# Three more 1 MB buffers for the weights of a decoder block's last stages, and the final norm's row loaded later

**Profile.** The page is one execution under the profiler, slowest core; times in us unless marked ns, Lnnn a source line. Parts: engine busy times, 40 slices in busy tenths (PEclk is TensorE's granted clock), DMA queues, the critical chain, the costliest instruction groups (busy, mean ns, idle before and its releaser), DMA issues.

```text
span 472.5 us, 5543 instructions; the slowest of 8 cores (464.1 to 472.5 us)
## 1 busy us (share of the span) xinstructions
PE 402.9 (85%) x2107; PEld 307.3 (65%) x2107; DVE 331.5 (70%) x484; ACT 253.8 (54%) x348; POOL 90.0 (19%) x73
## 2 busy tenths in 40 slices
PE   0483699999999999987999876689596999998984
PEld 0360488678876767865777775556375888886853
DVE  0482557996899999209899915773674988987884
ACT  3871445768520302179666436562544868776671
POOL 1001300000366660447688000000000000000000
PEclk9988599999999999999899998879888999999988
DMA  8999815746026745547440499229956599999951
GB/s 211 331 337 313 283 29 171 199 51 116 20 90 202 260 162 162 194 156 263 144 150 2 141 313 328 108 91 322 344 157 245 198 331 337 339 313 344 322 216 44
DMA packets 24568, 98.53 MB, mean 209 GB/s; under 512 B 1899, under 2 KB 6102, under 8 KB 18398
## 3 DMA queue, kind: packets, MB, share of 16 engines
q1 hardware_dynamic: 24542, 98.19, 64.0%
HBM read 96.09 MB, written 2.10 MB: 208 GB/s over the span
## 4 chain that ended last, share of the span: by engine, by line
PE 65%; DMA 12%; DVE 10%; ACT 6%; issue 4%; SPq 1%; DVEq 0%; ACTq 0%
PE pp L889 17%; PE pp L891 16%; PE pp L890 16%; DMA region<-in_w_ffn_down 5%; PE pp L884 3%; DMA region<-in_w_ada 2%; DMA region<-in_x 2%; ACT rounded L447 2%; DMA region<-in_w_out 2%; DVE rounded L455 2%; PE pp L1038 2%; PE pp L1115 1%; PE pp L1131 1%; PE pp L1151 1%; DVE region L1561 1%
## 5 line engine op out<-in xcount | busy, mean ns | idle before, releaser
L889 PE MATMUL pp<-rounded,rounded 128*128 128x512 f32 (+2 forms) x404 | 164.6, 408 | 16.5 <-DVE rounded L1609 4.2
L455 DVE TENSOR_TENSOR rounded<-region,rounded 128x1024 fp32r<-128x1024 f32 (+1 forms) x110 | 132.6, 1252 | 37.2 <-ACT rounded L447 36.9
L891 PE MATMUL pp<-rounded,rounded 128*128 128x512 f32 (+2 forms) x404 | 158.2, 391 | 0.0
L890 PE MATMUL pp<-rounded,rounded 128*128 128x512 f32 (+2 forms) x404 | 158.1, 391 | 0.0
L447 ACT ACTIVATE rounded<-region 128x1024 fp32r<-128x1024 f32 (+1 forms) x118 | 115.7, 1023 | 63.2 <-PE pp L891 28.7
L889 PEld LDWEIGHTS pp<-rounded,rounded 128*128 128x128 f32 x404 | 78.3, 194 | 45.9 <-issue 18.9
L890 PEld LDWEIGHTS pp<-rounded,rounded 128*128 128x128 f32 x404 | 78.6, 195 | 15.7 <-issue 1.4
L891 PEld LDWEIGHTS pp<-rounded,rounded 128*128 128x128 f32 x404 | 78.0, 193 | 16.0
L884 PE MATMUL pp<-ident,region 128*128 128x128 f32 x178 | 30.0, 325 | 18.8 <-ACT region L795 6.3
L884 PEld LDWEIGHTS pp<-ident,region 128*128 128x128 f32 x178 | 24.8, 168 | 27.0 <-issue 9.6
L1460 DVE TENSOR_SCALAR_CACHE_REDUCE region<-region,ss 128x1024 bf16<-128x1024 f32 x32 | 40.9, 1278 | 1.1
(11 more groups left out here) (234 smaller groups left out, 480.1 us busy)
## 6 DMA issues: line engine op xcount, KB each, us to landing
region<-in_w_ada SPq DMA_DIRECT2D x24, 1024.0 KB, 11.8
region<-in_w_in SPq DMA_DIRECT2D x17, 1024.0 KB, 5.6
region<-in_w_gate_up SPq DMA_DIRECT2D x16, 1024.0 KB, 8.1
region<-in_w_ffn_down SPq DMA_DIRECT2D x11, 1024.0 KB, 12.2
region<-in_w_gate_up SPq DMA_DIRECT2D x8, 768.0 KB, 7.9
region<-in_x SPq DMA_DIRECT2D x9, 512.0 KB, 9.6
region<-in_w_out SPq DMA_DIRECT2D x4, 1024.0 KB, 9.9
region<-in_w_branch_rec SPq DMA_DIRECT2D x2, 1024.0 KB, 8.9
```

Source lines behind the costliest of these rows:

```text
L455: engine.tensor_tensor(p["lo"], p["raw"], p["hi"].bitcast(F32), ALU.subtract).then_inc(lo_dve if name == "dve" else lo_pool, 1)
L889: pe.matmul(out, ah, bh, start=start, stop=False)
L890: pe.matmul(out, ah, bl, start=False, stop=False)
L891: return pe.matmul(out, al, bh, start=False, stop=stop)
```

**Old kernel.**

| | us |
|---|---|
| three runs of the kernel | 474.33, 474.94, 491.51 (median 474.94) |
| the profiled execution | 474.26 |
| span of its slowest core (core 0) | 472.5 |
| span of the other cores | 464.1 to 472.3 |
| PE busy on core 0 | 402.9 (85%) |
| DVE busy | 331.5 (70%) |
| ACT busy | 253.8 (54%) |
| transfers of the core | 98.53 MB, mean 209 GB/s |

**Computes.**

```
y_attn = attn @ w_branch_attn[layer]
...
y_rec = rec @ w_branch_rec[layer]
g_attn, g_rec = jnp.split(jax.nn.sigmoid(gates), 2, axis=-1)
mixed = (g_attn * y_attn + g_rec * y_rec) @ w_out[layer]
x = x + g1 * mixed
h2 = rmsnorm(x, norm2_w[layer]) * (1.0 + sc2) + sh2
ffn = (jax.nn.silu(h2 @ w_ffn_gate[layer]) * (h2 @ w_ffn_up[layer])) @ w_ffn_down[layer]
x = x + g2 * ffn
return rmsnorm(x, final_norm_w)
```

**Patch.** Three more slots. E0 lies where the attention's turned probabilities stood (free once weighing is done: `pv_full` 4), R0 where gates stood (free once mixing is done: `mix_ready` 2), A3 where the output product's left-hand side stood (free when the output product is done: `ring_used` of the first 16 pieces). wo2 goes to E0, wo3 to B0; from g0 on the chunks go round nine slots, so that chunk i waits for chunk i-9. The final norm's row is issued after d3, without a wait of its own.

```diff
+    offsets["E0"] = O_X + 3 * SLOT
...
     splits = 0
+    LAST_SLOTS = ["B0", "B1", "B2", "B3", "B4", "B5", "E0", "B0"]
+    NINE = ["B1", "B2", "B3", "R0", "B4", "B5", "E0", "B0", "A3"]
+    LAST_SLOTS += [NINE[i % 9] for i in range(len(last) - 8)]
+    FIRST_PIECES = len(pieces)
+    tenant["E0"], tenant["R0"], tenant["A3"] = (pv_full, 4), (mix_ready, 2), (ring_used, FIRST_PIECES + 16)
     for i, (name, dims, src) in enumerate(last):
-        chunk(name, f"B{i % 6}", dims, src, [dims[0] * dims[1] // 2] * 2, SECOND_RING, ("dve",))
+        chunk(name, LAST_SLOTS[i], dims, src, [dims[0] * dims[1] // 2] * 2, SECOND_RING, ("dve",))
...
         load(*[name for name, _, _ in last[6:14]])
-        sp.wait_ge(cols2_full, 1)
+        load(*[name for name, _, _ in last[14:36]])
         sp.dma_start(fin_row, T["final_norm_w"].rearrange("(o d) -> o d", o=1).broadcast_to([P, D])).then_inc(ends_loaded, 16)
-        load(*[name for name, _, _ in last[14:]])
+        load(*[name for name, _, _ in last[36:]])
```

**Estimate beforehand.** The load queue, slower than TensorE in gate, up and down, was taken as the bound. Without holes core 0 ends at 465.9, core 6 at 467.3; plus 1.76 around it 469.1, stated as 469.3 us, range 466.5 to 472.3.

**Outcome.** New time over old: 0.9862, so faster.

The changed kernel takes 468.32 us (median of 4 runs) against 474.85 for the kernel before on the same chip (4 runs): a ratio of 0.9862, with a 95% interval of 0.984 to 0.9885. That is 6.5 us less: clearly less than before, though still within the 2% that the prediction counts as no change. One run of each (479.31 and 491.51), in which cores had a lower granted clock than in the others, is left out of the ratio. The profiled execution took 468.0. The forecast was 469.3, with 466.5 to 472.3.

A forecast was written before the change was run, and what follows sets the result against it.

The forecast's parts named there:

- Queue slower than TensorE, 3.17 against 2.72 us: In gate, up and down: a 1 MB chunk takes the queue 3.17 us, TensorE 2.72; queue slower by 0.45 us.
- Three chunks moved into the holes of 340 and 361: Loads: three more chunks, 9.5 us of queue time, run during mixing, output product and norm, 340 to 370 us.
- Both holes of the down product vanish; 30.6 us for it: Down product, core 0: both TensorE waits vanish; eleven chunks and the turning take 30.6 us, to 458.8, saving 6.6.
- A core ends 37.5 us after g23; core 6 sets the end: Without TensorE holes, every core ends 37.5 us after finishing chunk g23; core 6 is last, at 467.3 us.
- 3.9 us to spare for d10, late from 3.34 us per MB on: Down product, core 0: chunk d10 lands at 448.9, needed at 452.8; it gets late from 3.34 us per MB.
- the first rival: Down product: at 300 GB/s d10 lands 3.8 us late, giving 472 to 474 us; chance 0.13.
- wo2 and wo3 earlier cost and bring nothing: Output product weights: earlier issue only lengthens the full queue; costed at nothing, at most 2.7 us gained with slack.
- the sooner output product: Output product: wo3 lands up to 2.7 us earlier and everything behind it, 466.4 us; chance 0.08.
- the queue that shares itself out: Before the output product: early loads delay wo3 by up to 6.3 us, 475.4 us, slower than before; chance 0.02.
- No wait that SP now has holds back one it had earlier.: Issue order on SP: mixing and ends of the output product's chunks come in list order, no load newly delayed; no size.
- The change does nothing: Down product: the holes come from the hidden rounding itself, not the loads; time stays 474.3 us; chance 0.04.
- TensorE loses its clock: Down product: without holes, slow 1.2 GHz products cost 0.20 us each, 26 eat the gain, all 132 give 495; chance 0.03.

The follow-up runs named there:

- the first runs: Against the kernel before (488.78 us): seven slots 0.9989, eight 0.999, nine with the norm's row at its old place 0.9988, six with only the row late 1.0009.
- two-product kernels: Kernel before (six slots) and changed (nine) without activations-low by weights-high product in gate, up, down: 472.89, 466.11 us; elsewhere six 472.7, seven 471.65, nine row-early 465.09, row-late 465.52.

**Why the prediction was right, and where it missed.**

The time came out 1 us under the forecast, and the mechanism as told; three terms beside it did not.

- **Queue slower than TensorE, 3.17 against 2.72 us.** Right for a chip that grants 1.00 in that stage, and the first runs show how much hangs on it: with 3.15 against 3.17 seven, eight and (with the row early) nine slots bring nothing that the intervals show. In its plainest form the check is the pairs of two-product kernels: 6.8, 7.2 and, with the row early, 7.6 us.
- **Three chunks moved into the holes of 340 and 361.** Half right. The first hole is full. The second stays mostly empty, at 0.20 on core 3: the queue is done at about 361 + 0.20 x 9 = 362.8 there and not at 366.4, wo3 having come at 336.34 and not at 337.82. On core 3, g9 is issued behind g0 at 369.31; the prediction had 369 on core 0, where it is 367.36. The three chunks are moved all the same.
- **Both holes of the down product vanish; 30.6 us for it.** Right on core 3. From its first product at 428.50 to 458.89 + 0.23 = 459.1 it is 30.6 us. On core 0, for which the sum was made, both holes are gone too, but it is 458.25 + 0.23 - 426.52 = 32.0 us, for the reason given below.
- **A core ends 37.5 us after g23; core 6 sets the end.** The first half is right to 0.4 us on six of the eight cores (core 0 ends 1.5 us later, core 1 1.0), the second is the step that failed. Issues of d8, behind g23, on core 3 and on core 0:
```profile
428.69 0.37 SPq L473 DMA_DIRECT2D region<-in_w_ffn_down  x1
...
426.71 0.37 SPq L473 DMA_DIRECT2D region<-in_w_ffn_down  x1
```
  428.69 + 37.5 = 466.2, measured 466.3. But the core that comes there last is another one, and comes 1.1 us earlier, than in the execution before, whose core 6 stood at 429.78. Which core is late there was read from a single execution and taken for a property of the core; in the three executions of the changed kernel behind the ratio the slowest is core 3, core 0, and cores 1 and 7 together. That is the 1 us by which the forecast was too high; on this term it was luck either way.
- **3.9 us to spare for d10, late from 3.34 us per MB on.** Mis-sized. On core 0, g9 goes out at 367.36 and may be there at 367.36 + 5.3 = 372.7; the split of d10 starts when it lands, at 451.43. Over 23.5 MB that is 78.7 / 23.5 = 3.35 us each, not 3.17: right at the limit that I had given.
```profile
451.43 2.01 ACT L453 ACTIVATE rounded<-region 128x1024 fp32r<-128x1024 f32 x2 [0.49 <-DMA region<-in_w_ffn_down]
```
  TensorE on core 0 has two small waits there:
```profile
453.81 0.49 PE L895 MATMUL pp<-rounded,rounded 128*128 128x512 f32 x1 [0.25 <-DVE rounded L461]
...
454.94 0.50 PE L895 MATMUL pp<-rounded,rounded 128*128 128x512 f32 x1 [0.17 <-DVE rounded L461]
```
  By 426.71 + 37.5 core 0 would end at 464.2; it ends at 465.7. Of these 1.5 us 1.3 lie in the down product: 31.7 us from its first start (426.52) to its last (458.25), where core 3 has 30.4. So the first rival, weights late at the end, took some 1.3 us of core 0, on which the end of the kernel did not hang. What the prediction held against it, "no 10 us of the stage was that slow", did not hold after the change, as these stretches of core 0 show:
```profile
380.00:400.00 20.00, 20.00 (x94) 16.65 (x93) 20.00 (x19) 16.68 (x18) 0.00 (x0) 1.00 0.99 336
400.00:420.00 20.00, 20.00 (x107) 17.14 (x106) 17.23 (x21) 15.23 (x21) 0.00 (x0) 1.00 0.94 311
420.00:430.00 10.00, 10.00 (x56) 8.63 (x55) 9.47 (x10) 8.96 (x12) 0.00 (x0) 1.00 0.98 267
430.00:450.00 20.00, 20.00 (x92) 16.31 (x91) 14.34 (x15) 11.87 (x14) 0.00 (x0) 1.00 0.97 332
```
  From 400 to 420 the queue has pauses (0.94). From 420 to 430 it moves 267 GB/s at a share of 0.98; that is where the norm's row now passes (issued at 415.76, landed 14.0 us later), and the kernels with two products show a like drop with the row late and not with it early. So the row seems to cost the full queue more than the 1.6 us of its term; how much was not measured on a chip that grants 1.00.
- **wo2 and wo3 earlier cost and bring nothing.** Right. The splits of wo1, wo2 and wo3 on core 3 follow each other by 4.64 and 3.27 us, by 4.65 and 3.19 on core 0 before:
```profile
328.43 2.01 ACT L453 ACTIVATE rounded<-region 128x1024 fp32r<-128x1024 f32 x2 [1.91 <-DMA region<-in_w_out]
...
333.07 2.01 ACT L453 ACTIVATE rounded<-region 128x1024 fp32r<-128x1024 f32 x2 [2.63 <-DMA region<-in_w_out]
...
336.34 2.00 ACT L453 ACTIVATE rounded<-region 128x1024 fp32r<-128x1024 f32 x2 [1.26 <-DMA region<-in_w_out]
```
  So neither the sooner output product nor the queue that shares itself out came to pass.
- **"No wait that SP now has holds back one it had earlier."** True as it stands. What it left out is that with nine slots and the row at its old place that wait would have held back g6 to g8, as the kernels with two products show from 352 to 358 us; the queue got much of that time back from 364 to 370, and the times differ by 0.43 us, within the intervals.
- **The change does nothing.** Fell on the chip of the result, and holds on the chip of the first four runs for seven, eight and (with the row early) nine slots, through another cause than the rival's: there the loads were hardly ever late.
- **TensorE loses its clock.** Not through the change: granted 1.00 from 380 to 450 with all of the 70 us busy. On other chips the clock was lower in the kernel before as well (over the whole span 0.887 to 0.925 by core in the runs of 482.73 us, 0.940 to 0.959 in the execution of the earlier trace rows), so it is no price of the change.

The rate of the loads bears on one rule of the Trainium skill. HBM Reference, section Specifications (TRN2), where the two figures of the prediction stand (it named the section behind it), gives about 358 GB/s to each of two cores that stream together. The stretches of 10 us or more at a DMA share of 0.98 to 1.00 moved 316 to 336 GB/s here, but for the one with the norm's row, 267; they agree with that rather than with the 425 of a core alone. 1 MB in 3.17 us stays the number to work with.

**What to carry to other kernels.**

A further buffer for weights moves a load into a time when the queue would be idle; it pays as long as the stage behind it is bound by the queue, and to the extent that it is. So work out the time per chunk on both sides, at each clock that a chip may grant, before counting on it: here 2.72 against 3.17 us gave 6.5 us, and 3.15 against 3.17 gave nothing that could be measured. Where a small transfer that waits should stand in the list is not settled by these runs: ahead of the loads it holds them back, behind them it passes through a full queue, and the two came out alike. And which core is last in one execution says little about the next.

**What was not expected of the hardware.**

The same kernel took 474.9 us in the runs of the result, and 481.6, 482.7 and 488.8 on three other occasions, each on a chip of its own. With that goes TensorE's granted clock from 380 to 450 us: 1.00 on all eight cores in the first, before and after; 0.81 to 0.84 on all eight of the chip of 488.8, with seven slots; 0.81 to 0.87 on cores 0 and 5 of the one of 482.7, with nine. Other than 1.00 (the 2.4 GHz level) these are neither of its two levels. The lower grant costs less than its number says: a chunk takes 3.15 us for 2.72, a factor of 1.16, where 1/0.81 is 1.23.

The Trainium skill (TensorE: Matmul & The Clock Gate, section Seeing it yourself) says that a limiter takes a whole die to 13/16 = 0.81 of the clock once three of its cores run dense products, and advises to reckon with that in kernels on all cores. The chip of 488.8 us agrees (0.81 to 0.84), the one of 482.7 nearly on cores 4 to 7 (0.82 and 0.83) and less on cores 0 to 3 (0.86); the one of the result, which grants 1.00 with all eight cores at work, does not.

What was left open: the change as it stands, nine slots with the row late, on the chip that grants 0.81 throughout, and seven or eight slots or the row alone with three products on one that grants 1.00, were not run.
